# First weights as plain f32 loads with casts on the engines, and three steps of a decoder block moved

## The chip, the cores and the metric

The kernel runs on the 8 cores of one Trainium2 chip. Each core does the whole block for one sequence of the batch and exchanges nothing with the others. The metric is the device time of the slowest core in microseconds (us). A profiled execution of the same program gives the trace; its rows are of the slowest core of that execution (core 1). Engines: PE is the matrix engine, DVE the vector engine, ACT the activation engine, POOL the general engine, which also issues the casting DMAs, and SP only issues DMAs (all plain loads, all DMA transposes).

## The reference

One layer of a decoder: RMSNorm of x, one input projection, then eight heads of sparse attention (compressed blocks, selected blocks, a sliding window, mixed by gates), sixteen heads of sliding-window attention with sinks, a SiLU gate on each half, the output projection, the residual and a last RMSNorm.

```
h = _rmsnorm(x, norm_g)                      # (2048, 2048) per core
proj = h @ w_in                              # q, k, v of both halves, z gates, ga
kc = _compress(_rope(kca)); vc = _compress(vca)
o_cmp, p_cmp = _compressed_attention(qa, kc, vc)
sel_idx = _select_blocks(p_cmp, S)           # top 16 of 32 blocks per query
o_sel = _selected_attention(qa, ksa, vsa, sel_idx)
o_win = _banded_attention(qa, kwa, vwa, 512)
gates = sigmoid(ga); o_a = g0 * o_cmp + g1 * o_sel + g2 * o_win
o_b = _banded_attention(qb, kb, vb, 128, sink=sinks)
x = x + concat(o_a * silu(za), o_b * silu(zb)) @ w_out
return _rmsnorm(x, final_g)
```

## The kernel before

The sequence is cut into 16 tiles of 128 rows. `plan_order` writes one list of items for all engines; each engine's program walks that list and does what concerns it, so an engine's own order is fixed by the list, and semaphores order the engines among each other.

The input projection goes in blocks of 512 columns: a block of tile t is 16 matmuls (kc = 0 to 15) of the transposed, normalised rows HT against a weight slab, into one PSUM bank. `dense` emits a block: matmuls ("mm"), the read-out on DVE or ACT ("post"), for roped blocks the sum ("sum"), and the turning of the result ("kt"). Its bank comes from a rotation of three (`BANKS[self.rot % 3]`, banks 2, 0, 1). A block waits until the block before in its bank has been read out.

Rows of x come by one load of 1 MiB per tile into three buffers XIN (SP, in `sync_program`; the load of tile t + 3 stands at item "xm" of tile t). "xs" is the squares on ACT and the reciprocal on DVE. "xm" is the scaling to bf16: ACT 1536 columns and POOL 512 for tiles 0 to 5, 14 and 15, DVE all of it for tiles 6 to 13, which are then turned by DMA. "prep" turns the other tiles on PE and scales them on DVE by the norm's weights. HB, the scaled rows, has two buffers.

The first weights, KC (k of the compressed, selected and window branch), lie in space R0, the second, VC (the v's), in R1. Both are loaded by POOL's casting DMAs, f32 to bf16 on the way (`thirds`: kc 0 to 7, 8 to 11, 12 to 15, the middle one on a semaphore of its own, d_most). The first load waits for tile 0 of x. SP holds tile 2 of x until the middle part of the first weights has landed, and tile 6 until that of the second.

The list begins with tiles 0 and 1 fully prepared, then the KC blocks of tiles 0 to 5, then the VC blocks of tiles 0 to 5, then both for each of tiles 6 to 15. Blocks Q01_GA and QA0 (queries and gates) follow for all tiles, with the hidden layer of the compression ("hid") after tiles 3 and 8. The gates are converted on DVE (`gates`: sigmoid from tanh, a maximum and a reciprocal) in three pieces: tiles 0 to 7 after tile 11, 8 to 13 after tile 14, 14 and 15 at the start of the attention.

`merge` then mixes attention steps with blocks QA1, K1_V1, ZA0 and KB_VB in small portions of matmuls. The first QA1 block stands wholly ahead of the attention, in bank 2. A step is a score matmul ("s"), an exp on ACT into px, and, six steps later (LA), the product with v ("v"). Four times the search for the kept blocks runs on DVE ("topk", `search`); its result is turned by PE into the bank that is free ("nbt", line 1187), copied by ACT, stored to DRAM and loaded back, widened, as a mask ("mask", SP), which DVE applies with a min ("mul") to the exp of the selected branch. `NBT_AT` says from which step the turn may come, at the next end of a block, and `NBT_BY` at which step the current block is finished at once so that it can.

Of the kernel before, what the change touches and what calls it, by code (L numbers as in the profile page):

```python
# [10 lines left out]
F32 = mybir.dt.float32  # L11
# [130 lines left out]
class Order:  # L142
# [48 lines left out]

    def dense(self, bid, tt):

        b = self.block(bid, tt, BANKS[self.rot % 3])
        self.rot += 1
        self.add("mm", b, 0, 16)
# [254 lines left out]
for _u in AU:  # L451
    if _u.sel is not None:
        TOPK_AT[_u.steps[0].f + LA + 1] = _u
        NBT_AT[_u.steps[0].f + LA + 9] = _u
        NBT_BY.add(_u.steps[0].f + LA + 12)

# [12 lines left out]
W1_AFTER = 4  # L469
RG_AT = {11: (0, 8), 14: (8, 14)}  # L470
RG_LAST = (14, NT)

# [10 lines left out]
def plan_order():  # L483
    o = Order()
    o.add("load", "w0")
    for t in range(2):
        o.add("xs", t)
        o.add("xm", t)
        o.add("prep", t)
    for t in range(FIRST):  # L490
        if t + 2 == W1_AFTER:
            o.add("load", "w1")
        if t + 2 < FIRST:
            o.add("xs", t + 2)
            o.add("xm", t + 2)
        o.dense(KC_KS_KW, t)
        if t + 2 < FIRST:
            o.add("prep", t + 2)
# [22 lines left out]
    for t in range(NT):  # L521
        o.dense(Q01_GA, t)
        o.dense(QA0, t)
        if t == 3:
            o.add("hid", 0)
        if t == 8:
            o.add("hid", 1)
        if 4 <= t < 12:
            o.add("part", "w4", t - 4)
        if t == 10:  # L530
            o.add("cout", 0)
            o.add("cout", 1)
        if t in RG_AT:
            o.add("rg", *RG_AT[t])
# [80 lines left out]
def blk_of(bid, tt):  # L615
# [9 lines left out]
N_PARTS = {KB_VB: 4}  # L625
LANDED = {KC_KS_KW: 2, VC_VS_VW: 2, QA0: 2, K1_V1: 12, QA1: 12, KB_VB: 16, ZA0: 20, QB0: 28, QB1: 24, ZA1: 36, ZB0: 32,
          ZB1: 44}
WO3_LANDED = 36


def alloc(nc, ctx):
# [28 lines left out]
    def sb(name, shape, dt):  # L660
        return ctx.enter_context(nc.sbuf_tensor(name, list(shape), dt))
# [99 lines left out]
    p.d_w = {R0: sem("d_wr0"), R1: sem("d_wr1"), QAW: sem("d_wqa")}  # L761
    p.d_most = [sem("d_most0"), sem("d_most1")]
    p.d_ht, p.d_g = [sem("d_ht0"), sem("d_ht1")], sem("d_g")
# [26 lines left out]
def sync_program(p):  # L790
# [37 lines left out]
    e.dma_start(out=p.GCOL[:], in_=p.gcol_d).then_inc(p.d_c1, 16)  # L828
    e.dma_start(out=p.XIN[0], in_=xv[0]).then_inc(p.d_x[0], 16)
    e.dma_start(out=p.XIN[1], in_=xv[1]).then_inc(p.d_x[1], 16)  # L830
    rope_table(0)
    e.wait_ge(p.d_most[0], 16)
    e.dma_start(out=p.XIN[2], in_=xv[2]).then_inc(p.d_x[2], 16)
# [3 lines left out]
    for it in ORDER.items:  # L837
        if it[0] == "xm":
# [82 lines left out]
def pool_program(p):  # L921
    e = p.nc.gpsimd
    LOADS = {"w_kbvb": KB_VB, "w0": KC_KS_KW, "w1": VC_VS_VW, "w2": QA0, "w3": K1_V1, "w4": QA1, "w_za0": ZA0, "w_qb0": QB0,
             "w_qb1": QB1, "w_za1": ZA1, "w_zb0": ZB0, "w_zb1": ZB1}

    def thirds(dst, src, sem, most):
        for kc, n, signal in ((0, 8, sem), (8, 4, most), (12, 4, sem)):
            e.dma_start(out=dst[:, kc:kc + n, :], in_=src[:, kc:kc + n, :]).then_inc(signal, 16)
# [9 lines left out]
    def load(nm):  # L938
# [4 lines left out]
        elif nm == "cw2":  # L943
            for v in range(2):
                e.dma_start(out=p.W2[:, v, :, :], in_=p.cw2_d[v]).then_inc(p.d_w2, 16)
        elif nm in ("w1k", "w1v"):
            v = ("w1k", "w1v").index(nm)
            e.wait_ge(p.pe_pm, blk_of((KC_KS_KW, VC_VS_VW)[v], NT - 1).n + 1)
            dst = (p.R0, p.R1)[v][:].rearrange("p (l j) -> p l j", l=32)
            for l0 in (0, 16):  # L950
                e.dma_start(out=dst[:, l0:l0 + 16, :], in_=p.cw1_d[v][:, l0:l0 + 16, :]
                            ).then_inc(p.d_w[(R0, R1)[v]], 16)
        else:
            bid = LOADS[nm]
# [46 lines left out]
    for it in ORDER.items:  # L1001
        if it[0] == "xm" and not by_dma(it[1]):
# [60 lines left out]
def pe_program(p):  # L1063
# [220 lines left out]
def act_program(p):  # L1284
# [45 lines left out]
    for it in ORDER.items:  # L1330
# [76 lines left out]
def dve_program(p):  # L1407
# [209 lines left out]
    for it in ORDER.items:  # L1617
# [136 lines left out]
```

## Time and profile before

| | us |
|---|---|
| median of 3 runs | 1243.65 (1239.16 to 1244.33) |
| the profiled execution | 1245.73 |
| its span on core 1, first to last instruction | 1244.7 |
| the other cores' spans | 1235.0 to 1240.6 |
| PE busy | 1170.1 |
| DVE, ACT, POOL busy | 699.1, 506.2, 290.0 |

The span is the profiled core's; the execution's own time is about 1 us longer. A row of the timeline gives the start, the duration, the engine, the line of the kernel, what is written from what, how many instructions are merged, and in brackets how long the engine had stood before and what ended that. Busy shares of PE are of modelled, pipelined matmuls. The idle time of an engine counts only where a chain that reaches the end runs through it.

### The profile page before, as it was taken

Reading aid. Unit: us, or ns where it says so; the run is one execution under the profiler, and the core shown is the slowest. Engines: PE = TensorE matmul, PEld = TensorE weight load, DVE = VectorE, ACT = ScalarE, POOL = GpSimd, SP = SyncE. Lnnn points to the kernel's source line nnn. Section 1 sums busy time; section 2 is a strip of 40 time slices with the busy share of each in tenths; the row PEclk is TensorE's granted clock in tenths of the full one; section 3 lists DMA queues with packets and bytes.
Section 4 is the critical chain, followed back from the end, with each engine's and each line's share of the span. In section 5 each row is a group of like instructions: output and inputs, shape, how many; then the busy total and the mean of one; then the engine's idle time right before and its main releaser. Section 6 shows DMA issues by size and latency. Waiting matters only on the chain.

```text
span 1244.7 us, 28446 instructions; the slowest of 8 cores (1235.0 to 1244.7 us)
## 1 busy us (share of the span) xinstructions
PE 1170.1 (94%) x7942; PEld 636.2 (51%) x7942; DVE 699.1 (56%) x1879; ACT 506.2 (41%) x942; POOL 290.0 (23%) x644
## 2 busy tenths in 40 slices
PE   1899899889999998999989999999999999999997
PEld 1444478645555555555657544555444444444443
DVE  1635434668787656686775656766633333343334
ACT  2555311057676455767756203536411111211121
POOL 1200201042423423332254105647410110000000
PEclk9999999999999999999999999999999999999999
DMA  8999778444564421847343544435172786334422
GB/s 178 218 236 215 143 131 121 77 90 73 100 109 67 69 44 24 131 65 125 61 65 51 84 79 77 71 48 78 27 105 55 178 196 250 144 144 161 169 102 102
DMA packets 146515, 138.90 MB, mean 112 GB/s; under 512 B 109760, under 2 KB 124992, under 8 KB 139328
## 3 DMA queue, kind: packets, MB, share of 16 engines
q1 hardware_dynamic: 129664, 91.75, 30.0%
q0 software_dynamic: 16704, 45.33, 22.6%
q8 instruction: 75, 1.23, 0.4%
q14 instruction: 72, 0.59, 0.2%
HBM read 133.99 MB, written 25.30 MB: 128 GB/s over the span
## 4 chain that ended last, share of the span: by engine, by line
PE 78%; DVE 7%; DMA 6%; issue 4%; ACT 3%; SPq 2%; DVEq 0%; POOL 0%; ACTq 0%; POOLq 0%
PE bk L1095 28%; PE pvt L1242 18%; PE sc L1095 13%; PE pvt L1175 7%; PE sc L1150 6%; DMA KV<-x 2%; SPq L842 2%; DMA R<-cmp_w 1%; DMA R<-w_big 1%; PE pvt L1220 1%; PE pvt L1120 1%; ACT px L1369 1%; PE pvt L1202 1%; PE sc L1202 1%; DVE U L1545 1%
## 5 line engine op out<-in xcount | busy, mean ns | idle before, releaser
L1095 PE MATMUL bk<-R,HT 128*128 128x512 bf16 (+1 forms) x1952 | 511.5, 370 | 16.6 <-DMA R<-w_big 7.5
L1369 ACT ACTIVATE px<-sc 128x512 bf16<-128x512 f32 (+4 forms) x432 | 220.9, 516 | 125.3 <-PE sc L1150 99.8
L1095 PEld LDWEIGHTS bk<-R,HT 128*128 128x128 bf16 x1952 | 182.8, 99 | 160.0 <-issue 41.1
L1095 PE MATMUL sc<-R,HT 128*128 128x512 bf16 x864 | 194.2, 381 | 0.0
L1150 PE MATMUL sc<-QYA,KV 128*128 128x512 bf16 (+3 forms) x544 | 179.6, 330 | 4.3 <-ACT px L1369 2.8
L1175 PE MATMUL pvt<-KV,px 128*128 128x129 bf16 x1302 | 141.8, 221 | 8.5 <-DVE tmps L1553 3.1
L1175 PEld LDWEIGHTS pvt<-KV,px 128*128 128x128 bf16 x1302 | 101.8, 98 | 88.3 <-issue 28.5
L1095 PEld LDWEIGHTS sc<-R,HT 128*128 128x128 bf16 x864 | 84.1, 98 | 98.0 <-issue 2.2
L1451 DVE TENSOR_TENSOR kr<-ta,tb 128x512 bf16<-128x512 f32 (+2 forms) x144 | 74.4, 526 | 29.2 <-DVE tb L1441 18.2
L1242 PE MATMUL pvt<-HT,QYA 128*128 128x512 bf16 x384 | 90.7, 379 | 0.0
L1369 ACT ACTIVATE U<-sc 128x512 bf16<-128x512 f32 (+4 forms) x144 | 64.8, 450 | 31.3 <-PE sc L1150 26.4
L1048 POOL TENSOR_SCALAR_AFFINE_SELECT px<-px 128x128 bf16<-128x128 bf16 x166 | 51.0, 310 | 103.5 <-ACT px L1369 101.6
L1373 ACT ACTIVATE px<-sc 128x1024 bf16<-128x1024 f32 (+1 forms) x32 | 31.1, 971 | 96.8 <-PE sc L1202 96.8
L1436 DVE TENSOR_TENSOR ta<-bk,rt 128x512 f32<-128x512 f32 (+2 forms) x86 | 45.8, 532 | 42.5 <-PE bk L1095 30.6
L1671 DVE TENSOR_TENSOR px<-px,KV 128x512 bf16<-128x512 bf16 (+3 forms) x160 | 62.0, 423 | 12.9 <-ACT px L1369 7.6
L1150 PEld LDWEIGHTS sc<-QYA,KV 128*128 128x128 bf16 x544 | 53.5, 98 | 21.1 <-issue 14.7
L997 POOL DMA_DIRECT2D R<-w_big x64 | 34.6, 541 | 124.0 <-PE sc L1095 70.8
L1242 PEld LDWEIGHTS pvt<-HT,QYA 128*128 128x128 bf16 x384 | 37.6, 98 | 45.3
L1033 POOL TENSOR_SCALAR_AFFINE_SELECT px<-px 128x512 bf16<-128x512 bf16 (+1 forms) x64 | 40.4, 631 | 80.8 <-ACT px L1373 80.8
L1399 ACT ACTIVATE px<-KV 128x2048 bf16<-128x2048 f32 x8 | 15.3, 1910 | 93.3 <-DVE KV L1678 93.3
L1474 DVE SCALAR_TENSOR_TENSOR tb<-ta,bk 128x512 f32<-128x512 f32 x42 | 28.9, 687 | 42.5 <-ACT ta L1317 41.8
L1242 PE MATMUL pvt<-HT,U 128*128 128x512 bf16 x192 | 49.3, 379 | 0.0
(168 smaller groups left out, 1445.5 us busy)
## 6 DMA issues: line engine op xcount, KB each, us to landing
KV<-x SPq DMA_DIRECT2D x19, 1024.0 KB, 7.4
R<-w_big POOLq DMA_DIRECT2D x64, 256.0 KB, 4.1
w_out<-w_out POOLq DMA_DIRECT2D x16, 512.0 KB, 6.5
R<-x SPq DMA_DIRECT2D x8, 1024.0 KB, 5.0
out<-KV SPq DMA_DIRECT2D x8, 1024.0 KB, 3.9
out<-R SPq DMA_DIRECT2D x7, 1024.0 KB, 3.8
rt<-ropeA SPq DMA_DIRECT2D x64, 96.0 KB, 3.9
HT<-w_out POOLq DMA_DIRECT2D x12, 512.0 KB, 5.1
```

Of the source, the lines that this page charges most:

```text
L997: e.dma_start(out=space(bid)[:, q, :], in_=(p.wkb_d if bid == KB_VB else p.wb_d[bid - 1])[:, q, :]).then_inc(p.d_w[SPACE[bid]], 16)
L1033: e.affine_select(out=old, in_=old, pattern=[[0, n], [-1, 128]], compare_op=ALU.is_ge, fill=0.0, base=-1, channel_multiplier=1)
L1048: e.affine_select(out=part, in_=part, pattern=[[1, 128]], compare_op=ALU.is_ge, fill=0.0, base=0, channel_multiplier=-1).then_inc(p.pool_m, 1)
L1095: i = e.matmul(p.BK[b.bank][:, 0:b.w], lhsT=p.HT[:, kc, b.tt * 128:(b.tt + 1) * 128], rhs=w_[:, kc, :], start=(kc == 0), stop=(kc == 15))
L1150: i = e.matmul(bank[:, s.lo:s.hi], lhsT=p.KA[u.k][:, u.br - 1, s.kt * 128:(s.kt + 1) * 128], rhs=qs, start=True, stop=True)
L1175: i = e.matmul(bank[:, (c % 2) * 256:(c % 2) * 256 + vv.shape[-1]], lhsT=px[0:rows, c * 128:(c + 1) * 128], rhs=vv, start=u.clear[half], s ...
L1242: i = e.matmul(p.BK[3 + m % 4][:, 0:512], lhsT=y[:, tt * 128:(tt + 1) * 128], rhs=p.WO[blk][:, c, :], start=(c == 0), stop=(c == 15))
L1369: e.activation(out=p.PX[s.f % NPX][0:rows, s.lo:s.hi], in_=p.BK[s.f % 2][0:rows, s.lo:s.hi], func=ACTF.Exp, scale=1.0 / math.sqrt(128.0)). ...
L1373: e.activation(out=p.PXB[s.f % 3].rearrange("p (e c) -> p e c", e=2)[:, :, c0:512], in_=p.SCB[s.f % 2].rearrange("p (e c) -> p e c", e=2)[ ...
L1436: e.tensor_tensor(out=p.TA[:, 0:w].rearrange("p (h d) -> p h d", d=hd), in0=ps.rearrange("p (h d) -> p h d", d=hd), in1=bc_mid(cos, 2 * nh ...
L1451: e.tensor_tensor(out=o, in0=ta, in1=tb, op=ALU.add).then_inc(p.dve_kr, 1)
L1671: e.tensor_tensor(out=px, in0=px, in1=p.MASK[s.u.k][:, s.kt, c], op=ALU.min).then_inc(p.dve_mul, 1)
```

## The change

- The first weights (KC) are no longer cast by a DMA. SP loads them as four plain f32 quarters of 1 MiB into spaces not yet in use (QAW and R1), between x0, x1 and x2. DVE casts three and a half quarters into R0, ACT half of the last. Item "w0" stands for these casts; tile 0 is prepared before the second. Matmuls of the first block wait per quarter, and the turning of tile 1 stands inside the first block (`inside`).
- SP no longer holds x2, x3 or x4 back. Of the second weights (VC) kc 0 to 7 come as two plain f32 loads on SP, queued ahead of x4, and are cast by POOL in eight pieces ("w1h"), two ahead of each KC block from tile 2 on. kc 8 to 15 stay with POOL's casting DMA, which now also waits for the casts of the first weights. The first VC block also waits for POOL's eight pieces.
- The second gate conversion is dropped from its place after tile 14: tiles 8 to 15 are converted at the start of the attention.
- The bank rotation is moved by two after tile 3 of the Q01_GA and QA0 blocks.
- The turn of the search's result comes three steps later (`NBT_AT`, `NBT_BY`).
- Counts of landed loads follow.

```diff
@@ def dense
+        if inside:
+            self.add("mm", b, 0, 8)
+            self.add(*inside)
+            self.add("mm", b, 8, 16)
+        else:
+            self.add("mm", b, 0, 16)
@@ steps of the search
-        NBT_AT[_u.steps[0].f + LA + 9] = _u
-        NBT_BY.add(_u.steps[0].f + LA + 12)
+        NBT_AT[_u.steps[0].f + LA + 12] = _u
+        NBT_BY.add(_u.steps[0].f + LA + 15)
@@
-RG_AT = {11: (0, 8), 14: (8, 14)}
-RG_LAST = (14, NT)
+RG_AT = {11: (0, 8)}
+RG_LAST = (8, NT)
@@ def plan_order
-    o.add("load", "w0")
-    for t in range(2):
-        o.add("xs", t)
-        o.add("xm", t)
-        o.add("prep", t)
+    o.add("xs", 0)
+    o.add("xm", 0)
+    o.add("w0", 0)
+    o.add("prep", 0)
+    o.add("w0", 1)
+    o.add("xs", 1)
+    o.add("xm", 1)
+    o.add("w0", 2)
+    o.add("w0", 3)
     for t in range(FIRST):
...
-        o.dense(KC_KS_KW, t)
+        o.add("w1h", 2 * t)
+        o.add("w1h", 2 * t + 1)
+        if t == 0:
+            o.dense(KC_KS_KW, t, ("prep", 1))
+        else:
+            o.dense(KC_KS_KW, t)
...
         if t == 3:
             o.add("hid", 0)
+            o.rot += 2
@@ SP
+    first_weights(0)
+    first_weights(1)
     e.dma_start(out=p.XIN[1], in_=xv[1]).then_inc(p.d_x[1], 16)
+    first_weights(2)
+    first_weights(3)
     rope_table(0)
-    e.wait_ge(p.d_most[0], 16)
     e.dma_start(out=p.XIN[2], in_=xv[2]).then_inc(p.d_x[2], 16)
...
-                if t == 3:
-                    e.wait_ge(p.d_w[R0], 32)
                 if t == 4:
-                    e.wait_ge(p.d_x[2], 16)
+                    e.wait_ge(p.dve_w0, 2)
+                    for i in range(2):
+                        e.dma_start(out=p.W0F[i].rearrange("p (k c) -> p k c", k=4),
+                                    in_=p.wb_d[VC_VS_VW][:, 4 * i:4 * i + 4, :]).then_inc(p.d_w1[i], 16)
                 if t == FIRST:
-                    e.wait_ge(p.d_most[1], 16)
+                    e.wait_ge(p.d_most1, 16)
@@ POOL
-        for kc, n, signal in ((0, 8, sem), (8, 4, most), (12, 4, sem)):
+        for kc, n, signal in ((8, 4, most), (12, 4, sem)):
...
                 e.wait_ge(p.d_x[W1_AFTER % 3], 16 * (W1_AFTER // 3 + 1))
+                e.wait_ge(p.dve_w0, 4)
+                e.wait_ge(p.act_w0, 1)
...
+        elif it[0] == "w1h" and it[1] >= 4:
+            i = it[1] - 4
+            if i == 0:
+                e.wait_ge(p.dve_w0, 4)
+                e.wait_ge(p.act_w0, 1)
+            e.wait_ge(p.d_w1[i // 4], 16)
+            e.tensor_copy(out=p.R1[:, 512 * i:512 * i + 512], in_=p.W0F[i // 4][:, 512 * (i % 4):512 * (i % 4) + 512]
+                          ).then_inc(p.pool_w1, 1)
@@ PE
+                if b.bid == VC_VS_VW:
+                    e.wait_ge(p.pool_w1, 8)
+                    e.wait_ge(p.d_most1, 16)
...
+            if b.n == 0 and kc % 4 == 0:
+                e.wait_ge(p.dve_w0, kc // 4 + 1)
+            if b.n == 0 and kc == 14:
+                e.wait_ge(p.act_w0, 1)
@@ ACT
+        elif kind == "w0" and it[1] == 3:
+            e.wait_ge(p.d_w0[3], 16)
+            e.copy(out=p.R0[:, 7168:8192], in_=p.W0F[3][:, 1024:2048]).then_inc(p.act_w0, 1)
@@ DVE
+        elif kind == "w0":
+            i = it[1]
+            n = 1024 if i == 3 else 2048
+            e.wait_ge(p.d_w0[i], 16)
+            e.tensor_copy(out=p.R0[:, 2048 * i:2048 * i + n], in_=p.W0F[i][:, 0:n]).then_inc(p.dve_w0, 1)
```

## Rows read from the trace of the kernel before

**Rows 1.** The page, part 4: the chain that ended last, shares by engine.

```profile
PE 78%; DVE 7%; DMA 6%; issue 4%; ACT 3%; SPq 2%; DVEq 0%; POOL 0%; ACTq 0%; POOLq 0%
```

**Rows 2.** Waits of PE, whole span: us in total, times, longest.

```profile
PE bk L1187 <- DVE nb L1597: 4.9, 3, 2.3
```

**Rows 3.** Chain that ended last, 0 to 60 us: start, duration, what.

```profile
1.99 7.59 DMA KV<-x
...
11.43 17.26 DMA R<-w_big
...
29.03 5.80 PE bk L1095 x16
```

**Rows 4.** Stretches: length, busy time of each engine, PEclk, DMA share, GB/s moved.

```profile
2.00:12.00 10.00, 0.00 (x0) 0.00 (x0) 0.06 (x1) 3.68 (x5) 1.78 (x3) 1.00 0.80 220
...
28.00:42.00 14.00, 10.61 (x54) 4.73 (x55) 5.32 (x10) 8.31 (x9) 3.56 (x3) 1.00 0.99 319
```

**Rows 5.** Timelines of DVE, POOL and PE, 0 to 62 us.

```profile
37.28 2.36 DVE L1636 TENSOR_TENSOR HT<-pvt,gcol 128x1024 bf16<-128x1024 bf16 x2
...
45.65 0.15 DVE L1622 RECIPROCAL rstd<-ss 128x1 f32<-128x1 f32 x1
...
46.04 1.55 POOL L1006 TENSOR_SCALAR QYA<-KV,rstd 128x512 bf16<-128x512 f32 x1 [2.82 <-DVE rstd L1622]
...
48.84 3.62 PE L1095 MATMUL bk<-R,HT 128*128 128x512 bf16 x16
...
61.30 3.62 PE L1095 MATMUL bk<-R,HT 128*128 128x512 bf16 x16
```

**Rows 6.** Timelines of SP, PE and ACT, 56 to 141 us.

```profile
56.14 0.33 SPq L853 DMA_DIRECT2D KV<-x  x1
...
128.19 3.61 PE L1095 MATMUL bk<-R,HT 128*128 128x512 bf16 x16 [1.77 <-DVE tb L1441]
...
130.36 1.91 ACT L1292 ACTIVATE px<-KV 128x2048 bf16<-128x2048 f32 x1 [5.17 <-DMA KV<-x]
...
134.56 1.05 PE L1075 MATMUL pvt<-ident_s,QYA 128*128 128x128 bf16 x16 [2.53 <-ACT QYA L1300]
135.45 5.30 PE L1095 MATMUL sc<-R,HT 128*128 128x512 bf16 x16
```

**Rows 7.** Timeline of DVE: one sum with POOL idle, one beside POOL.

```profile
47.90 0.69 DVE L1451 TENSOR_TENSOR kr<-ta,tb 128x512 bf16<-128x512 f32 x1
...
128.19 1.03 DVE L1451 TENSOR_TENSOR kr<-ta,tb 128x512 bf16<-128x512 f32 x1 [0.17 <-DVE tb L1441]
```

**Rows 8.** Timelines of PE and DVE, 236 to 253 us.

```profile
241.73 5.26 PE L1095 MATMUL bk<-R,HT 128*128 128x512 bf16 x16 [3.96 <-DVE tb L1441]
...
236.85 0.23 DVE L1509 TENSOR_SCALAR gates<-gates 128x144 f32<-128x144 f32 x1
...
239.07 0.42 DVE L1436 TENSOR_TENSOR ta<-sc,rt 128x256 f32<-128x256 f32 x1 [0.38 <-DVE U L1515]
...
251.97 0.16 DVE L1528 TENSOR_SCALAR rd<-pvt 128x4 f32<-128x4 f32 x1 [1.11 <-PE pvt L1175]
```

**Rows 9.** Timelines of PE and DVE about the turns; one stretch after the last.

```profile
268.91 0.54 PE L1187 MATMUL bk<-ident_s,nb 128*32 128x128 bf16 x4 [2.05 <-DVE nb L1597]
...
270.32 1.01 PE L1095 MATMUL bk<-R,HT 128*128 128x512 bf16 x2 [0.43 <-ACT U L1383]
...
281.83 0.39 PE L1175 MATMUL pvt<-KV,px 128*128 128x129 bf16 x4
...
492.38 0.38 PE L1187 MATMUL bk<-ident_s,nb 128*32 128x128 bf16 x4 [2.31 <-DVE nb L1597]
...
556.65 2.32 PE L1095 MATMUL bk<-R,HT 128*128 128x512 bf16 x10
...
279.60 0.42 DVE L1671 TENSOR_TENSOR px<-px,KV 128x512 bf16<-128x512 bf16 x1 [1.77 <-DMA KV<-kept]
...
559.20:563.60 4.40, 3.60 (x28) 1.85 (x26) 3.37 (x9) 3.56 (x9) 1.93 (x6) 1.00 0.22 41
```

More of the change, by code:

```diff
@@ L190, in block, with dense @@
         return b
-    def dense(self, bid, tt):
+    def dense(self, bid, tt, inside=None):
         b = self.block(bid, tt, BANKS[self.rot % 3])
         self.rot += 1
-        self.add("mm", b, 0, 16)
+        if inside:
[4 more added lines that the diff above has]
+            self.add("mm", b, 0, 16)
         self.add("post", b)
@@ L625 @@
 N_PARTS = {KB_VB: 4}
-LANDED = {KC_KS_KW: 2, VC_VS_VW: 2, QA0: 2, K1_V1: 12, QA1: 12, KB_VB: 16, ZA0: 20, QB0: 28, QB1: 24, ZA1: 36, ZB0: 32,
-          ZB1: 44}
-WO3_LANDED = 36
+LANDED = {KC_KS_KW: 0, VC_VS_VW: 1, QA0: 2, K1_V1: 11, QA1: 10, KB_VB: 15, ZA0: 18, QB0: 26, QB1: 23, ZA1: 34, ZB0: 31,
+          ZB1: 42}
+WO3_LANDED = 35
 def alloc(nc, ctx):
@@ L689, in alloc @@
     p.R1 = sb("R1", [128, 8192], BF16)
+    halves = [flat(p.QAW).bitcast(F32), p.R1[:].bitcast(F32)]
+    p.W0F = [halves[i // 2][:, 2048 * (i % 2):2048 * (i % 2) + 2048] for i in range(4)]
     xo0 = KV[0][:, 0:8192].bitcast(F32)
@@ L761, in alloc @@
     p.d_w = {R0: sem("d_wr0"), R1: sem("d_wr1"), QAW: sem("d_wqa")}
-    p.d_most = [sem("d_most0"), sem("d_most1")]
+    p.d_most1 = sem("d_most1")
+    p.d_w1 = [sem(f"d_w1{i}") for i in range(2)]
+    p.pool_w1 = sem("pool_w1")
+    p.d_w0 = [sem(f"d_w0{i}") for i in range(4)]
+    p.dve_w0, p.act_w0 = sem("dve_w0"), sem("act_w0")
     p.d_ht, p.d_g = [sem("d_ht0"), sem("d_ht1")], sem("d_g")
@@ L829, in sync_program, with first_weights @@
     e.dma_start(out=p.XIN[0], in_=xv[0]).then_inc(p.d_x[0], 16)
+    def first_weights(i):
+        e.dma_start(out=p.W0F[i].rearrange("p (k c) -> p k c", k=4), in_=p.wb_d[KC_KS_KW][:, 4 * i:4 * i + 4, :]
+                    ).then_inc(p.d_w0[i], 16)
+    first_weights(0)
+    first_weights(1)
     e.dma_start(out=p.XIN[1], in_=xv[1]).then_inc(p.d_x[1], 16)
+    first_weights(2)
+    first_weights(3)
     rope_table(0)
-    e.wait_ge(p.d_most[0], 16)
     e.dma_start(out=p.XIN[2], in_=xv[2]).then_inc(p.d_x[2], 16)
@@ L922, in pool_program @@
     e = p.nc.gpsimd
-    LOADS = {"w_kbvb": KB_VB, "w0": KC_KS_KW, "w1": VC_VS_VW, "w2": QA0, "w3": K1_V1, "w4": QA1, "w_za0": ZA0, "w_qb0": QB0,
+    LOADS = {"w_kbvb": KB_VB, "w1": VC_VS_VW, "w2": QA0, "w3": K1_V1, "w4": QA1, "w_za0": ZA0, "w_qb0": QB0,
              "w_qb1": QB1, "w_za1": ZA1, "w_zb0": ZB0, "w_zb1": ZB1}
     def thirds(dst, src, sem, most):
-        for kc, n, signal in ((0, 8, sem), (8, 4, most), (12, 4, sem)):
+        for kc, n, signal in ((8, 4, most), (12, 4, sem)):
             e.dma_start(out=dst[:, kc:kc + n, :], in_=src[:, kc:kc + n, :]).then_inc(signal, 16)
@@ L954, in load @@
             bid = LOADS[nm]
-            if nm == "w0":
-                e.wait_ge(p.d_x[0], 16)
-            elif nm == "w2":
+            if nm == "w2":
                 e.wait_ge(p.d_x[(NT - 1) % 3], 16 * ((NT - 1) // 3 + 1))
@@ L961, in load @@
                 e.wait_ge(p.d_x[W1_AFTER % 3], 16 * (W1_AFTER // 3 + 1))
+                e.wait_ge(p.dve_w0, 4)
+                e.wait_ge(p.act_w0, 1)
             if bid in EARLY:
-                thirds(space(bid), p.wb_d[bid], p.d_w[SPACE[bid]], p.d_most[EARLY.index(bid)])
+                thirds(space(bid), p.wb_d[bid], p.d_w[SPACE[bid]], p.d_most1)
             else:
@@ L1081, in matmuls @@
         if k0 == 0:
-            if b.tt == 0:
+            if b.tt == 0 and b.bid != KC_KS_KW:
                 e.wait_ge(landed, count)
-                if b.bid in EARLY:
-                    e.wait_ge(p.d_most[EARLY.index(b.bid)], 16)
+                if b.bid == VC_VS_VW:
+                    e.wait_ge(p.pool_w1, 8)
+                    e.wait_ge(p.d_most1, 16)
             wait_rows_turned(e, p, b.tt)
@@ L1109, in hidden @@
     def hidden(v):
-        e.wait_ge(p.d_w[(R0, R1)[v]], 64)
+        e.wait_ge(p.d_w[(R0, R1)[v]], (32, 48)[v])
         e.wait_ge(p.act_kt, blk_of(VC_VS_VW, NT - 1).j + 1)
```

## The prediction

> **What bounds the kernel now.** I read the chain that ended last first [rows 1]: 78% of it lies on PE, so a microsecond counts where PE waits, or where work that feeds PE is late. The waits of PE, largest first, and the chain of the first 60 us then give three places. (a) The start: x tile 0 lands at 9.58, only then is the first weight load issued, its last part lands at 28.69, and the first block runs from 29.03 to 34.83, at half clock since PE had stood [rows 3]. From 61.30 PE runs nearly without a gap, until tiles 12 to 15 of x come late [rows 6]: a wait of 1.77 before a block, one of 2.53 before the transposes of tile 14, and 16 matmuls in 5.30 that take 3.62 warm, so 6.0 in all. (b) The first QA1 block, ahead of the first attention: it waits 3.96 and then runs at half clock, 5.26 instead of 3.62 [rows 8]. (c) The turning of the search's result: 4.9 in three waits [rows 2].
>
> **The start.** Removed: a casting load of 4 MiB in f32 that took 17.26, 243 GB/s of f32 read [rows 3]. Added: the same bytes as four plain loads of 1 MiB on SP's queue, in the order x0, two quarters, x1, two quarters, first rope table, x2. The plain x loads give the rate: 220 GB/s from 2 to 12 us, ramp included, then 319 [rows 4]. So 2.2 MB are there at 12.0; x0, x1 and the four quarters are 6.3 MB, the last at 12.0 + 4.1/0.319 = 24.9. Casts: DVE's first three lie under the loads. The last quarter is split: ACT's 1024 columns, by two thirds of a 1536-wide one (as long as POOL's 512, 1.55 [rows 5]), 1.0; DVE's 1024, at most the 1.2 of a two-input pass of that width [rows 5]. The first block thus ends near 27, 8 earlier than 34.83.
>
> That lead is not kept. x2 lands at 24.9 + 1.15/0.319 = 28.5. DVE's list now holds the reciprocal of tile 2 ahead of the scaling of tile 1 (prep 1, 2.36 [rows 5]), which had been done long before: x2 at 28.5, squares and reciprocal to 31.0, prep 1 to 33.4, rope and sum of block 0 to 35.6, prep 2 to 38. Reciprocal 3 comes at 38 and prep 3 follows. Behind x3, SP now puts 2 MiB of the second weights (first half, plain) ahead of x4: 6 rope tables, x3, these 2.1 MB and x4 after the 6.3 MB and x2, 12.1 MB in all, so x4 lands at 12.0 + 9.9/0.319 = 43.0. Squares (1.91 [rows 6]) and the root behind them take some 2.6 with their hand-overs and give reciprocal 4 at 45.6; before it stood at 45.65 [rows 5]. So the fourth block starts where it did, 48.84, and the first VC block at 61.30 likewise [rows 5]: gain 0, bounds +1.2 (a stream at 335) and -4 (at 280, x4 at 47.4).
>
> POOL casts the first half of the second weights, eight pieces of 128x512, in its order behind "load w1" (which waits for x4) and behind its share of tiles 4 and 5. Bounds per piece: nothing (a gain is excluded, since the piece is new work) and 1.55, the nearest row [rows 5], f32 to bf16 of the same shape with a multiply by a column. Two pieces lie between tiles 4 and 5. Tile 5's share follows tile 4's (46.04 [rows 5]) by one turn of DVE's list, 5.2 (prep 2.36, rope and sum 2.2, hand-overs 0.6), and ends at 52.8; six pieces follow: end 52.8 to 62.1. The first VC block waits for all: 0 to -0.8. I take 1.1, nearer to the row, and no wait. The cover is the six KC blocks; queued behind the wait on POOL is nothing until tile 14. DVE's sums with two SBUF inputs pay while POOL works: 1.03 beside 0.69 [rows 7], 0.3 on each of some three, which the 0.5 of uncertainty in x4 hides.
>
> The gain of this part comes later. x6 waited for the middle part of the second weights, until 56.14 [rows 6]; these are now only the last 2 MiB, issued near 43.6 and through with their first half near 51 (1.05 MB at 243 beside x5's 1.05 at 319, 7.6). So x6 to x8 and G are out of the queue 5 earlier. Squares 6 still follow the first VC block, so the x chain does not start earlier, but transposes and x9 to x11 find the queue empty: I take 2 of the 5 (bounds 0 and 5). The chain ends in x15, for which ACT stands idle until 130.36, and with it PE [rows 6]; so the end of this stage moves by what the chain gains. **Start: +2.0, bounds -4 and +5.**
>
> The Trainium skill, DMA: Bandwidth & Descriptors, Specifications, puts a core's HBM limit at about 358 GB/s, whoever casts; by it the 4.2 MB would need 11.7, an estimate, against 13.1 at the measured 319, and the last quarter would land 1.4 sooner. The trace's 319 decides here.
>
> **Gates and banks.** Today the first QA1 block takes the bank of QA0's tile 15 and waits until DVE has roped it. DVE is late, partly by the second gate conversion, which starts at 236.85 and lets the next rope begin at 239.07, 2.2 [rows 8]. With the rotation moved by two after tile 3 (under the hidden layer's 7 us, so it costs nothing), QA0's tile 14 is the last in that bank; its rope ends before 236.85. PE's wait of 3.96 goes, and with it the cold 1.64: 5.6. What is late next: the conversion of tiles 8 to 15 now stands after the first QA1 block, by the six tiles' 2.2 some 2.6, instead of some 1.1 for two (both estimates), ahead of the first finish, before which DVE idles 1.11 [rows 8]; moved up by 5.6 with PE, DVE would be there some 0.7 late. **+4.9, bounds 3.5 and 5.6.**
>
> **The search.** The turn comes three steps later, and where the current block is unfinished it is finished at once, in one lump. Places 0 and 2 wait 2.05 and 2.31 [rows 9], place 1 the rest of 4.9; place 3 waits for nothing, and already has a lump, 10 matmuls in 2.32. After the waits come 0.4 for ACT's copy and some matmuls at half clock (two in 1.01, which take 0.59 warm) [rows 9]; I put 1.0 for these at places 0 and 2, an estimate. So 3.4, 1.0 and 3.7 go. A lump is no extra work, but the steps after it lack filler: in the 4.40 behind place 3's, PE is busy 3.60 [rows 9], so 0.8, and I take 1.0 for each of three new lumps (9 to 12 matmuls), and give back 0.4 at place 3. The mask goes through ACT, a DMA out and DMAs in: 10.2 from turn (269.4) to first min, for which DVE waited 1.77 [rows 9]. At place 0 the turn would end at 271.2 on today's scale, the min start at 281.4, and the first masked product follow at 281.9, where it stands at 281.83 today: gain 0, the wait has only moved. At place 1 the gain is 1.0 - 1.0; at place 2, whose masks had time, 2.7. **Sum +3.0, bounds -1 and +5.5.**
>
> **Sum.** 2.0 + 4.9 + 3.0 = 9.9. The profiled execution took 1245.73; less 9.9 is 1235.8. It lies 2.1 over the median of the runs, 1243.65, so on that scale 1233.8. A measurement of this kernel can tell about 0.5% (6.2 us) from no change.
>
> **Rivals.**
> 1. The masks become the bound at place 2 as at place 0, so (c) gives nothing: 1236.8. For it: DVE already waits for a mask at place 0. Against: at place 2 no min waits for a DMA.
> 2. The early first block carries: if x2 to x5 come faster than DVE's list lets me believe, and the x chain with them, the start gives 6: 1229.8. Against: the chain of reciprocal and prep.
> 3. The stream with 2 MiB ahead of x4 falls to 280 GB/s: the fourth block is 4 late and the start -4: 1239.8.
> 4. Slower than before: POOL's casts become the gate of the first VC block. Its price is 6 pieces after 52.8 against 61.30; every us over 1.4 per piece costs 6. With 7.9 from the other parts it decides from 2.7 per piece; at 4 the time is 1233.8 + 2.0 + 15.6 = 1251.4. For it: POOL and DVE slow each other in the trace, 1.03 beside 0.69 [rows 7]. Against: POOL's own rows stay at 1.55 also under DVE's ropes. The Trainium skill, GPSIMD Engine Reference, Specifications, says that POOL shares its SBUF interfaces with VectorE and contends with two-SBUF-input instructions; by that rule these casts stretch, and the lengthened sum agrees.
> 5. The bank move does not free the block, because the 3.96 is another wait than the bank's: 1238.7. Against: the releaser that the row names is DVE's rope, L1441 [rows 8].
>
> **How the numbers follow.** Likeliest 0.52; rival 1 0.17, rival 2 0.12, rival 3 0.10, rival 4 0.05, rival 5 0.04. The terms' bounds all at one end give 1227.5 and 1245.7, which is rarer than 1 in 10 on either side; taking rivals 1 to 3 and 5 in, the range is 1226 to 1242. Faster by over 0.5% (under 1237.4): the likeliest but for 0.03, rival 2, and two thirds of rival 1, 0.72. Slower by over 0.5% (over 1249.9): rival 4, 0.05. Same: 0.23.
>
> **What would show it.** The first block ends near 27, the fourth starts at 47 to 50, the first VC block at 60 to 62.5; squares 15 begin 1 to 3 earlier than 130.36; PE waits under 0.5 before the first QA1 block, which takes 3.6; no wait of PE for the search's result, but one for a min at the first masked product of place 0. Wrong if: x4 lands after 46; POOL's pieces exceed 1.6; the first QA1 block still waits; the turn's waits come back as waits for masks.

## The result, and the profile after

The changed kernel takes 1252.62 us in the median (1251.13 to 1255.41), the kernel before 1242.34 in the runs beside it: a ratio of 1.0077, 95% interval 1.0059 to 1.0096. The change makes the kernel slower by 9.6 us; 1233.8 was predicted, and the range to 1242 did not hold it. The profiled execution took 1251.13; its slowest core is now core 2. Over the four runs the slowest core lies 6.8 above the mean of the eight, in 14 runs of the kernel before 4.8. Runs in which the cores of a die showed a lower granted clock and took longer are left out everywhere. The view by core: span, mean granted clock.

```profile
core 0: 1249.7 us, clock 0.988
core 1: 1240.3 us, clock 0.990
core 2: 1250.1 us, clock 0.986
```

The waits of PE on core 2 (total, times, longest) answer to [rows 2]. The wait for the search's result is gone, as intended; a small one for the rope in the turn's bank and a large one for the mins of the masks stand in its place (2.6 of the latter, longest 0.6, on core 1 before).

```profile
PE pvt L1219 <- DVE px L1723: 11.4, 10, 7.3
...
PE bk L1231 <- DVE tb L1488: 1.2, 2, 0.9
```

PE's timeline, from the start to the first QA1 block, answers to the blocks of [rows 3, 5, 6, 8]. The first block runs in two halves and ends at 28.7. But prep 4 (the turning of tile 4) waits 4.76, the fourth block starts at 51.62 (48.84 before) and the first VC block at 65.66 (61.30). Tile 14 no longer waits, nor does the first QA1 block, which runs warm (granted clock 1.00 from 236 to 240).

```profile
16.77 3.57 PE L1139 MATMUL bk<-R,HT 128*128 128x512 bf16 x8 [1.76 <-DVE HT L1688]
...
25.42 3.29 PE L1139 MATMUL bk<-R,HT 128*128 128x512 bf16 x8
...
49.54 1.87 PE L1114 MATMUL pvt<-ident_s,QYA 128*128 128x128 bf16 x16 [4.76 <-ACT QYA L1344]
51.62 5.35 PE L1139 MATMUL bk<-R,HT 128*128 128x512 bf16 x15 [0.22 <-issue]
...
65.66 3.62 PE L1139 MATMUL bk<-R,HT 128*128 128x512 bf16 x16
...
134.29 1.06 PE L1114 MATMUL pvt<-ident_s,QYA 128*128 128x128 bf16 x16
...
236.11 3.40 PE L1139 MATMUL bk<-R,HT 128*128 128x512 bf16 x15
```

Place 0 answers to [rows 9]: timelines of PE, DVE, ACT and SP. The search ends at 261.97. The lump (the rest of the running block in one go) holds PE until 264.9, then the turn waits for the rope of the block whose bank it takes (L1488, queued on DVE behind a finish). ACT has copied by 266.92; SP is at that moment issuing the transpose of that same block, then a rope table, and issues the store only at 269.86. The min starts at 281.74; PE waits 7.26, and its next four products take 0.59 instead of 0.39.

```profile
262.36 2.54 PE L1139 MATMUL bk<-R,HT 128*128 128x512 bf16 x10
265.81 0.38 PE L1231 MATMUL bk<-ident_s,nb 128*32 128x128 bf16 x4 [0.92 <-DVE tb L1488]
...
282.52 0.59 PE L1219 MATMUL pvt<-KV,px 128*128 128x129 bf16 x4 [7.26 <-DVE px L1723]
```

```profile
261.21 0.76 DVE L1644 TENSOR_SCALAR nb<-sco,U 128x32 bf16<-128x32 f32 x4
...
265.14 0.41 DVE L1488 TENSOR_TENSOR tb<-bk,rt 128x256 f32<-128x256 f32 x1
...
281.74 0.76 DVE L1723 TENSOR_TENSOR px<-px,KV 128x512 bf16<-128x512 bf16 x2 [10.79 <-DMA KV<-kept]
```

```profile
266.34 0.58 ACT L1430 COPY U<-bk 32x512 bf16<-32x512 bf16 x1 [3.99 <-PE bk L1231]
```

```profile
266.64 2.16 SPq L847 DMA_TRANSPOSE QYA<-kr  x1
268.90 0.52 SPq L826 DMA_DIRECT2D rt<-ropeA  x1
269.86 0.35 SPq L901 DMA_DIRECT2D kept<-U  x1
271.79 5.17 SPq L917 DMA_DIRECT2D KV<-kept  x6
```

Before, on core 1, the last transpose had been issued well ahead of ACT's copy, which ended at 270.17, and the store followed at once:

```profile
264.61 1.18 SPq L825 DMA_TRANSPOSE QYA<-kr  x1
...
270.24 0.34 SPq L870 DMA_DIRECT2D kept<-U  x1
271.87 4.19 SPq L886 DMA_DIRECT2D KV<-kept  x6
```

One core is not enough to see where the time went, so I worked out the length of six stretches in the traces of all eight cores and took the mean (us; "the mean core" below): from the span's start to the first Q01 block; from there to the first attention score; and, between finishes of attention units on DVE (96 in all), place 0 (finish 7 to 11), place 1 (17 to 27), place 2 (52 to 61) and place 3 (61 to 96). Labels from e1 on are the experiments below; the last columns are the measured ratio with its interval, and the difference that it means at 1243.

| kernel | start | to attention | place 0 | place 1 | place 2 | place 3 | ratio | us |
|---|---|---|---|---|---|---|---|---|
| before | 158.1 | 83.7 | 25.0 | 60.0 | 53.5 | 154.5 | 1 | |
| after | 160.9 | 77.5 | 31.0 | 65.4 | 52.9 | 153.9 | 1.0077 (1.0059 to 1.0096) | +9.6 |
| e1 | 160.9 | 77.6 | 24.8 | 60.4 | 53.2 | 154.2 | 0.9966 (0.9954 to 0.9979) | -4.2 |
| e2 | 156.2 | 77.4 | 24.9 | 60.3 | 54.0 | 154.0 | 0.9954 (0.9941 to 0.9966) | -5.7 |
| e3 | 160.3 | 83.0 | 24.8 | 60.1 | 53.6 | 154.1 | 1.0007 (0.9998 to 1.0017) | +0.9 |
| e4 | 156.8 | 83.4 | 30.7 | 64.2 | 53.2 | 153.8 | 1.0083 (1.0070 to 1.0097) | +10.3 |
| e5 | 160.5 | 77.4 | 27.0 | 64.0 | 52.7 | 154.0 | 1.0011 (1.0000 to 1.0022) | +1.4 |
| e6 | 155.9 | 77.5 | 24.7 | 60.6 | 53.4 | 154.1 | 0.9938 (0.9923 to 0.9954) | -7.7 |
| e7 | 157.4 | 78.5 | 25.2 | 60.0 | 53.8 | 154.6 | 0.9966 (0.9952 to 0.9981) | -4.2 |
| e8 | 156.9 | 83.5 | 24.7 | 62.0 | 53.5 | 154.5 | 1.0027 (1.0013 to 1.0041) | +3.4 |
| e9 | 168.1 | 77.6 | 24.8 | 60.4 | 53.8 | 154.4 | 1.0040 (1.0026 to 1.0055) | +5.0 |
| e10 | 156.3 | 77.3 | 24.8 | 60.5 | 52.5 | 153.8 | 0.9934 (0.9917 to 0.9950) | -8.2 |
| e11 | 154.4 | 77.4 | 24.9 | 60.5 | 52.7 | 154.1 | 0.9928 (0.9915 to 0.9941) | -8.9 |

In the mean core the change costs 2.8 at the start, gains 6.2 at gates and banks, loses 6.0 at place 0 and 5.4 at place 1, and gains 0.6 at each of the last two. These add up to 6.8; the rest of the 9.6 comes mostly from the slowest core, which lies 2.0 further above the mean. The 158.1 of the kernel before holds a stall of one core (see the start, below): e2, e4, e7 and e8, whose start is the same, have 156.2 to 157.4, and against those the start costs nearer 4.

### The profile page after: what moved, and what is told of

It reads as the page before. It is cut to its first block, busy times and chain, and to the rows that moved or that the text cites. A ratio compares the mean times of both kernels' runs of the same rounds, so it can differ in the third digit from the quotient of the medians.

```text
span 1250.1 us, 28377 instructions; the slowest of 8 cores (1240.3 to 1250.1 us)
## 1 busy us (share of the span) xinstructions
PE 1166.5 (93%) x7805; PEld 637.5 (51%) x7942; DVE 703.9 (56%) x1880; ACT 507.3 (41%) x943; POOL 297.0 (24%) x648
## 4 chain that ended last, share of the span: by engine, by line
PE 77%; DVE 8%; DMA 6%; issue 4%; ACT 3%; SPq 1%; DVEq 1%; POOL 0%; ACTq 0%; POOLq 0%
PE bk L1139 27%; PE pvt L1286 18%; PE sc L1139 16%; PE pvt L1219 6%; PE sc L1194 5%; DMA KV<-x 3%; DMA R<-cmp_w 1%; DMA KV<-kept 1%; ACT px L1416 1%; PE pvt L1164 1%; PE pvt L1264 1%; DVE px L1723 1%; DVE U L1592 1%; DVE QYA L1612 1%; PE pvt L1246 1%
## 5 line engine op out<-in xcount | busy, mean ns | idle before, releaser
L1139 PE MATMUL bk<-R,HT 128*128 128x512 bf16 (+1 forms) x1882 | 493.9, 370 | 11.2 <-issue 4.8
L1194 PE MATMUL sc<-QYA,KV 128*128 128x512 bf16 (+3 forms) x515 | 168.6, 327 | 5.7 <-ACT px L1416 3.7
L1498 DVE TENSOR_TENSOR kr<-ta,tb 128x512 bf16<-128x512 f32 (+2 forms) x144 | 74.8, 529 | 30.8 <-DVE tb L1488 17.6
```

Source lines behind the costliest of these rows:

```text
L1194: i = e.matmul(bank[:, s.lo:s.hi], lhsT=p.KA[u.k][:, u.br - 1, s.kt * 128:(s.kt + 1) * 128], rhs=qs, start=True, stop=True)
L1498: e.tensor_tensor(out=o, in0=ta, in1=tb, op=ALU.add).then_inc(p.dve_kr, 1)
```

## The experiments

**e1: the search back.** The changed kernel with one edit:

```diff
-        NBT_AT[_u.steps[0].f + LA + 12] = _u
-        NBT_BY.add(_u.steps[0].f + LA + 15)
+        NBT_AT[_u.steps[0].f + LA + 9] = _u
+        NBT_BY.add(_u.steps[0].f + LA + 12)
```

> The changed kernel with the turn of the search's result back at its old steps (from step 9, forced at 12); start, gates and banks as changed. Theory T, the search's move is the loss: in the trace of the changed kernel the mean core loses 6.7 us between the finishes around the first search and 5.7 around the second, and gains 1.3 in all around the third and fourth; so this kernel should be about 11 us faster than the changed one, 1240 to 1243, even with the kernel before or up to 0.3% faster. The first masked product of place 0 should follow without a wait of over 3 us. Rival S, the start's new loads are the loss and the later places only show it: it stays at 1249 to 1253.

Measured 0.9966, 13.8 below the changed kernel, more than the 11 expected: theory T holds, rival S falls. Places 0 and 1 are back at 24.8 and 60.4, and on the slowest core the longest wait for a min is 0.6; the three waits for the search's result are back with 4.9.

```profile
PE bk L1231 <- DVE nb L1644: 4.9, 3, 2.3
...
PE pvt L1219 <- DVE px L1723: 2.7, 8, 0.6
```

**e2: gates and banks alone.** The kernel before with

```diff
-RG_AT = {11: (0, 8), 14: (8, 14)}
-RG_LAST = (14, NT)
+RG_AT = {11: (0, 8)}
+RG_LAST = (8, NT)
...
             o.add("hid", 0)
+            o.rot += 2
```

> The kernel before with the gate conversion of tiles 8 to 15 at the start of the attention and the bank rotation moved by two, nothing else. Theory T: from the first Q01 block to the first attention score the changed kernel takes 77.5 us in the mean of the cores where the kernel before takes 83.7, so 6 us faster than before, 1236 to 1238 (the prediction had 4.9). Rival G, the later conversion is paid at the first finishes: within 2 us of the kernel before.

Measured 0.9954, 5.7 faster, where 4.9 had been predicted. The conversion of eight tiles is indeed paid near the first finish, but little of it: first score to first finish takes 6.1 in the mean core, 5.7 before.

**e3: the start alone.** The changed kernel with the search, the gates and the rotation of before (edit of e1, and that of e2 the other way round).

> The kernel before with the start alone changed: plain loads of the first weights, casts on DVE and ACT, half of the second cast by POOL; gates, banks and search as before. Theory T: the first Q01 block starts at 160.9 in the mean of the cores in the changed kernel, at 158.1 before, so the start loses about 3 us in the mean core and 0 to 3 in the slowest: 1242 to 1246. The prediction's own step would give 1241.7. Rival S: the start carries the whole loss, 1250 or more.

Measured 1.0007: no difference that this measurement can tell, though the first Q01 block is 2.2 later in the mean core. The time is that of the slowest core: over the runs the mean core is 2.2 longer than before, but the slowest lies 3.6 above it instead of 4.8. Why the cores lie closer together is not shown: in the traces Q01 begins between 157.1 and 162.3 in e3, and before between 154.3 and 159.3 but for the stalled core, 163.3.

**e4: the search alone.** The kernel before with the edit of e1 the other way round.

> The kernel before with the turn of the search's result moved alone (from step 12, forced at 15). Theory T: 8 to 12 us slower than before, 1251 to 1255, with a wait of PE for a min of 3 to 8 us at the first masked product of place 0, and the lump of about ten matmuls paid in full at places 0 and 1. The prediction's step would give 3.0 us faster, 1240.6. Rival S: within 2 us of the kernel before.

Measured 1.0083, as theory T had it: this edit alone makes the whole loss. Core 1, the slowest, again waits for the turn's bank (L1441) behind a lump, and 5.38 for the min:

```profile
266.19 2.54 PE L1095 MATMUL bk<-R,HT 128*128 128x512 bf16 x11
269.97 0.38 PE L1187 MATMUL bk<-ident_s,nb 128*32 128x128 bf16 x4 [1.24 <-DVE tb L1441]
...
284.72 0.59 PE L1175 MATMUL pvt<-KV,px 128*128 128x129 bf16 x4 [5.38 <-DVE px L1671]
```

e2, e3 and e4 add up to 5.5, the three together cost 9.6. The search costs 10.3 beside the old parts and 13.8 beside the new ones; the intervals, some 1.7 and 2.8 on either side, allow most of that difference, and what the rest is stays open.

**e5: the store ahead of the transpose.** The changed kernel; SP's list holds back the last transpose ahead of each of the first two turns until the mask's loads are issued:

```diff
-    for it in ORDER.items:
+    for it in turn_first(ORDER.items):
...
+    turns = [i for i, it in enumerate(items) if it[0] == "nbt"]
+    ahead = {max(i for i in range(n) if items[i][0] == "kt") for n in turns[:2]}
+    for i, it in enumerate(items):
+        if i in ahead:
+            held.append(it)
+            continue
+        out.append(it)
+        if it[0] == "mask":
+            out.extend(held)
```

> The changed kernel, but at the first two searches SP stores the turned result and loads the mask before it issues the transpose of the block that ended just ahead of the turn. In the changed kernel this transpose and a rope table stand between ACT's copy and the store (1.9 to 2.9 us at place 0, 1.6 at place 1), and the store takes 2.4 instead of 1.6. Theory T, the mask is late by a sum of which SP's queue is a part: first min of place 0 about 3 us earlier after the search's end (17.4 becomes 14 to 14.7), place 1 about 1, together 3 to 4 us faster than the changed kernel, 1248 to 1250. Rival Q, the queue is the whole of it: 10 us faster, 1242. Rival B, only the bank matters: no change, 1252 to 1253.

Measured 1.0011, 8.2 faster than the changed kernel (some 5.6 to 10.8 by the intervals): the time is twice what theory T gave the queue, nearer to rival Q, while the first min of place 0, 13.9 after the search's end, is near the 14 to 14.7 of theory T. In the mean core place 0 is 4.1 and place 1 1.4 shorter; the slowest core gains more, since the late mask hits the cores unequally (in the changed kernel the first min of place 0 comes 15.9 to 19.8 after the search's end, by core; over the runs the slowest core lay 6.8 above the mean, 4.3 here). SP and DVE on its slowest core:

```profile
266.21 0.34 SPq L917 DMA_DIRECT2D kept<-U  x1
267.84 4.25 SPq L933 DMA_DIRECT2D KV<-kept  x6
272.24 1.48 SPq L863 DMA_TRANSPOSE QYA<-kr  x1
```

```profile
274.51 0.76 DVE L1739 TENSOR_TENSOR px<-px,KV 128x512 bf16<-128x512 bf16 x2 [4.39 <-DMA KV<-kept]
```

From the search's end to the first min of place 0, in means of eight cores:

| | before | after | e5 |
|---|---|---|---|
| search's end to turn (lump, bank's rope) | 0.37 | 3.84 | 3.84 |
| turn to the end of ACT's copy | 1.15 | 1.11 | 1.11 |
| copy to the issue of the store (SP's queue) | 0.07 | 2.40 | 0.09 |
| store to the first load | 1.62 | 2.42 | 2.02 |
| first load to first min | 7.53 | 7.62 | 6.84 |
| sum | 10.75 | 17.39 | 13.89 |

So of 6.6, 3.5 are the later turn and 3.1 the queue and the slower store; no run takes the later turn away by itself. The slower store (2.42 to the first load, 1.62 before) can hardly be the transpose's: on every core that has landed within 0.23 of the store's issue, while the rope table behind it lands 1.3 to 2.3 after. The Trainium skill, DMA: Bandwidth & Descriptors, Issuing engines are not separate DMA queues, says that DMAs of all issuing engines run on the same 16 DMA engines and interleave. The 2.42 beside the rope table fits that; but in e5, with neither ahead of it, the store still takes 2.02, so what slows it is in part open.

**e6: second weights by the casting load again.** As e1, without the two plain loads ahead of x4, without POOL's casts; `thirds` loads kc 0 to 7 as well.

```diff
-                    for i in range(2):
-                        e.dma_start(out=p.W0F[i].rearrange("p (k c) -> p k c", k=4),
-                                    in_=p.wb_d[VC_VS_VW][:, 4 * i:4 * i + 4, :]).then_inc(p.d_w1[i], 16)
...
-        for kc, n, signal in ((8, 4, most), (12, 4, sem)):
+        for kc, n, signal in ((0, 8, sem), (8, 4, most), (12, 4, sem)):
...
-                    e.wait_ge(p.pool_w1, 8)
```

> As e1 (start, gates and banks as changed, search at its old steps), but the second weights come wholly by the casting load behind x4 again, none as plain f32 ahead of x4, and POOL casts nothing; the first weights stay plain with casts on DVE and ACT. Theory T, the 2 MiB ahead of x4 are what makes the start late: x4 lands near 39 instead of 45.6 (core 5), the fourth block starts near 46 instead of 52, the first Q01 block starts in the mean of the cores at 156 to 158 instead of 160.8, and the time falls by 1 to 4 us against e1, 1235 to 1238. Rival F, the plain first weights with their casts ahead of prep 1 and reciprocal 2 are the cause: fourth block still at 50 or later, time as e1, 1238.5.

Measured 0.9938, 3.5 below e1, and Q01 5.0 earlier: theory T. Means of eight cores, before, changed kernel, e6: x4 lands at 39.2, 45.1, 37.5; the fourth block starts at 48.3, 51.3, 47.7; the first VC block at 61.3, 65.2, 60.1. The plain first weights, with x2 to x4 no longer held back, thus gain at most some 1 us; the 2 MiB ahead of x4 cost about 5. PE on its slowest core:

```profile
33.97 1.87 PE L1101 MATMUL pvt<-ident_s,QYA 128*128 128x128 bf16 x16 [4.69 <-ACT QYA L1330]
...
48.01 1.05 PE L1101 MATMUL pvt<-ident_s,QYA 128*128 128x128 bf16 x16 [2.14 <-ACT QYA L1330]
48.90 3.62 PE L1125 MATMUL bk<-R,HT 128*128 128x512 bf16 x16
```

**e7: banks alone.** e2 without the edit of RG_AT and RG_LAST.

> The kernel before with the bank rotation moved by two and nothing else; the second gate conversion stays after tile 14. Theory T, the bank alone frees the first QA1 block: PE waits under 0.5 there and the time is that of e2, 1237 to 1239. Rival C, the conversion is what holds the ropes: PE still waits 1 to 2.5 before that block, 1240 to 1242.

Measured 0.9966; e2's interval overlaps. The first QA1 block has no wait, so theory T holds for the block; the table gives the banks 5.2 of the 6.4 that e2 gains before the attention. From the first score to the first finish it then takes 6.9 in the mean core, in e2 6.1; so the dropped conversion is worth some 2 more (1.2 and 0.8), which the time does not tell from nothing.

```profile
234.54 3.62 PE L1096 MATMUL bk<-R,HT 128*128 128x512 bf16 x16
```

**e8: the lump alone.** The kernel before; the turn stays, and the running block is finished at once at the step of the changed kernel.

```diff
+        if _u.sel < 2:
+            LUMP_AT.add(_u.steps[0].f + LA + 15)
...
+        if f0 + i in LUMP_AT:
+            piece(16 if cur is None else 16 - cur[1])
```

> The kernel before with the turn at its old steps, but the block that runs at the first and second search is finished in one lump at the step at which the changed kernel does it (11 and 12 matmuls); no result is turned later. Theory T, the lump is paid in full where the steps behind it are bound by ACT's exps: place 1 takes 2.7 us more, place 0 1 to 2.5 more, 1246 to 1249 in all. The prediction's 1.0 for each lump would give 1245.5. Rival M, only the late mask costs: as the kernel before, 1243.5.

Measured 1.0027, 3.4 for two lumps. The first lies ahead of finish 7, a stretch not in the table: finish 1 to 7 takes 25.9 instead of 24.2, 1.7; place 1 takes 2.0 more. Rival M falls; a lump is paid with most of its 2.5. That the steps behind it are bound by ACT and so gain little from the filler taken away is argued, not shown: in the 5.0 us behind the first lump PE is idle 0.86, and its waits of over 0.15 there are for ACT (0.20, 0.26) and POOL (0.17). Place 1 of the changed kernel, 5.4, is so 2.0 lump, 1.4 queue (e5), and 2.0 that no run separates; in the traces the turn there comes 5.8 after the search's end instead of 0.4, the first min 18.2 instead of 14.5.

**e9: the second block ahead of tile 2.** As e6, with this list of the first tiles in place of the loop:

```diff
+    o.dense(KC_KS_KW, 0, ("prep", 1))
+    o.add("xs", 2)
+    o.add("xm", 2)
+    o.dense(KC_KS_KW, 1)
+    o.add("prep", 2)
+    o.add("xs", 3)
+    o.add("xm", 3)
+    o.add("load", "w1")
+    o.dense(KC_KS_KW, 2)
+    o.add("prep", 3)
+    o.add("xs", 4)
...
```

> As e6, with the list of the first six tiles in another order: the KC block of tile 1 stands ahead of the turning of tile 2, prep 1 ahead of the squares and reciprocal of tile 2, prep 2 ahead of KC block 2, prep 3 and 4 ahead of block 3, prep 5 ahead of block 4. In e6 PE stands 4.7 us before the turning of tile 2 (core 4, at 33.97) while the weights of block 1 are there since 25.4. Theory T, the order of the list holds the second block: it starts near 29.5 instead of 35.4, the first VC block at 57 to 58 instead of 60.3 (its weights land at 57.3), and the first Q01 block 1 to 3 earlier; 1232 to 1235. Rival X, the x chain of tiles 12 to 15 sets the end of this stage whatever the first blocks do: first VC block earlier, Q01 not, 1235.

Measured 1.0040, 12.7 worse than e6: both expectations missed. The second block came early, but on DVE each reciprocal now stood behind the rope of the block ahead, and PE waited 5.6 twice:

```profile
29.83 3.79 PE L1130 MATMUL sc<-R,HT 128*128 128x512 bf16 x16
...
51.39 1.86 PE L1106 MATMUL pvt<-ident_s,QYA 128*128 128x128 bf16 x16 [5.59 <-ACT QYA L1335]
...
62.95 1.86 PE L1106 MATMUL pvt<-ident_s,QYA 128*128 128x128 bf16 x16 [5.56 <-ACT QYA L1335]
```

It settles something else. The first VC block starts 12.3 later than in e6 and the first Q01 block 12.2: what the first blocks lose is passed on in full. From the one to the other it takes 95.7 in the changed kernel, 95.8 in e6, 95.7 in e9. Rival X spoke of a gain; e11 shows that this is passed on too.

**e10: third and fourth turn late.** e6 with the search's three steps added for `_u.sel >= 2` alone.

> As e6, with the search's turn moved by three steps at the third and fourth place alone. Theory T: in the changed kernel the stretches around these two places are each about 0.5 us shorter in the mean of the cores than before (the prediction had 2.7 and 0.4), so 0 to 1 us faster than e6, 1234 to 1235, no wait of PE for a mask there. Rival P, the prediction's term: 3 us faster than e6, 1232.

Measured 0.9934, not to be told from e6; the intervals, taken alone, would just let in rival P's 3. The table gives 0.9 at place 2 and 0.3 at place 3, and over the runs the mean core gains 1.0 on e6, each measured against the kernel before, as theory T had it.

**e11: reciprocals ahead.** e10, tiles 3 to 5 scaled one place earlier:

```diff
+    o.add("xs", 2)
+    o.add("xm", 2)
     for t in range(FIRST):
+        o.dense(KC_KS_KW, t, ("prep", 1) if t == 0 else None)
...
+        if t + 3 < FIRST:
+            o.add("xs", t + 3)
+            o.add("xm", t + 3)
         if t + 2 < FIRST:
             o.add("prep", t + 2)
```

> As e10, with squares, reciprocal and scaling of tiles 3, 4 and 5 one place earlier in the list, ahead of prep 2, 3 and 4 instead of behind them. In e6 PE stands 2.1 us before the turning of tile 4 although x4 has landed at 37.5 and its reciprocal needs only squares; on DVE it stands behind prep 3. Theory T, DVE's order sets the start, and the first VC block passes its date on in full to the first Q01 block (from one to the other 95.5 us in e6, 95.5 in e9, 95.5 in the changed kernel): the fourth block starts at 45 to 46 instead of 47.7, the first VC block near 58 instead of 60.3, and the time falls by 2 to 3 us against e10, 1231 to 1232. Rival H, a reciprocal that stands ahead of a prep holds that prep as in e9: fourth block later, 1236 or more.

Measured 0.9928 (0.9915 to 0.9941): by time not told apart from e10, but in the mean core the fourth block starts at 45.5 instead of 47.9, the first VC block at 58.7 instead of 60.4 and Q01 at 154.4 instead of 156.3, as theory T had it: the 1.7 of the VC block is passed on, and rival X falls. Prep 4 has no wait:

```profile
44.92 1.05 PE L1099 MATMUL pvt<-ident_s,QYA 128*128 128x128 bf16 x16
45.81 3.62 PE L1123 MATMUL bk<-R,HT 128*128 128x512 bf16 x16
```

This version, without the second weights' plain loads and with the turn moved at two places only, is 8.9 faster than the kernel before and beats both.

## Why the prediction was wrong

**The search: the step that turned the sign.** It was put at +3.0 and is -10.3 alone (e4). Two things failed. First, "10.2 from turn to first min" was carried to the new place as a constant, and the wait at place 0 was taken as only moved, gain 0. In the mean core it is 13.6 at the new place, 10.4 at the old, and the turn itself comes 3.8 after the search's end instead of 0.4; place 0 loses 6.0. Three steps later the free bank is another one, that of the block at whose end the turn stood before: its rope delays the turn, and its transpose, with a rope table, the store. Core 1 stood 8.6 earlier at the first finishes, so that on the old scale its turn ended at 264.26 + 8.6 = 272.9 (271.2 predicted) and its min started at 276.29 + 8.6 = 284.9 (281.4 predicted; 279.60 before). The prediction counted ACT, a DMA out and DMAs in, and not the queue into which they were moved. Second, a lump at 1.0: it costs 1.7 and 2.0 in the mean core (e8). From finish 1 to 7, where the old wait and the new lump both lie, the changed kernel is only 0.4 shorter. Place 1, "1.0 - 1.0", lost 5.4 in the changed kernel. Place 2, put at 2.7, gained 0.6 to 0.9, place 3, put at 0.4, 0.3 to 0.6, in the table. For the 271.2 no working is given, and the bounds all at the slow end add up to 1245.2, not 1245.7; neither changes the account.

None of the rivals was this. Rival 1 had masks become the bound, but at place 2, and worth no more than the gain; that a moved wait can exceed the one removed was in no case, and slower had 0.05, given to POOL's casts. The sign "the turn's waits come back as waits for masks" did come, 7.26 on core 2.

**The start: +2.0 predicted, no difference measured (e3), in the mean core a loss of 3 to 4.** The weights came nearly as worked out: last quarter at 25.7 in the mean core, 24.9 predicted, first block done at 28.7 on core 2 (27). The failed step is "the fourth block starts where it did". x4 was put at 43.0, by 319 GB/s, and lands at 45.1 in the mean core; the stretch from 26 to 46 moved less, 305 GB/s, on core 2:

```profile
26.00:46.00 20.00, 14.20 (x75) 7.10 (x73) 11.05 (x16) 9.01 (x10) 3.61 (x3) 0.83 0.92 305
```

That is rival 3's mechanism at half its size. Of the about 358 GB/s that the Trainium skill, DMA: Bandwidth & Descriptors, Specifications, gives as a core's limit, this stretch shows 305; the measurement decides. The second failure was to read the x chain's waits of [rows 6] as the limit of the stage: on core 1 the way from the first VC block to Q01 took 102.0, on the seven others 95.7 to 97.6. The stall was that core's in that execution; with the same start, every core of e2, e4, e7 and e8 takes 95.7. x6 was issued at 50.9 on core 2, near the 51 predicted, and nothing came of it, for the stage takes 95.7 on every core of the changed kernel too. Squares 15 began at 128.94, 1.4 earlier, inside the 1 to 3 that were named as a sign, but no core of this trace has the stall (one of e1 has, 99.9), and the sign proves nothing. The "half clock" of the old first block is read from its matmuls, which start 0.43 apart at first and 0.22 at the end; the granted clock of that stretch reads 1.00.

**POOL's casts (rival 4) gate nothing.** Eight pieces, minimum, median and maximum in ns; bounds were 0 and 1.55, the value taken 1.1:

```profile
L1045 POOL CAST R<-QYA x8: 607/615/934, 49.3 to 57.6; 128x512 bf16<-128x512 f32 x8
```

They were done at 58.2, before 65.66. The Trainium skill, GPSIMD Engine Reference, Specifications, has POOL share its SBUF interfaces with VectorE, with contention where a DVE instruction has two SBUF inputs. The trace agrees, and shows how little it is: of the 64 pieces on eight cores, the nine that run 0.46 to 0.59 beside a sum of DVE (L1498, two SBUF inputs) take 0.93 to 1.07, the other 55, with at most 0.40 of such a sum beside them, no more than 0.62.

**Gates and banks: the mechanism right.** +4.9 predicted, 5.7 measured (e2, 4.2 to 7.3 by the interval). The wait is gone, the block takes 3.40 in 15 recorded matmuls, and e7 shows that the bank was the cause of the wait: rival 5 falls.

## What to carry to other kernels

When a step is moved, write out for every queue that its successors pass through what stands ahead of them at the new place, and price each: here a transpose and a rope table on one queue were worth 8 us (e5). A measured latency belongs to its place in the lists. And before a stall of the slowest core is priced as the limit of a stage, compare the length of that stage on all cores.

## What the runs showed of the hardware

POOL casts 128x512 from f32 to bf16 in 0.61, while the same shape with a multiply by a column takes it 1.56 or more in the same trace. That scaling took 1.56 to 1.57 for tiles 0 and 1 on all cores before; in the changed kernel 13 of the 16 run over 1 us beside DVE's casts of the weights and take 2.2 to 2.6, the other three 1.57. The issue of a DMA transpose holds SP for 1.2 us in the median of the 1344 on eight cores, for 2.0 or more in one of twenty, and at most for 6.3. Four MiB of first weights as plain f32 loads are all there at 25.7 in the mean core, by casting loads at 27.0, with the same x tiles on the way: in this start it hardly mattered who casts.
